# Scores by values as pairs of half-height matmuls into two banks

## The edit

The two banks are filled together. The contraction block `jt` of 128 rows is cut into a lower half (partitions 0 to 63) and an upper half (64 to 127). In the first step every matmul of the block becomes a pair: the lower half into bank 0 and the upper half into bank 1, both with all 128 output rows and 512 columns. After six pairs TensorE waits for the new semaphore `o_halves`, which the last pair raises, one for each of its two matmuls. Then the halves change banks and six more pairs follow. `tp_ready` is raised by the two matmuls of the twelfth pair.

```diff
+        o_halves = sem("o_halves")
...
                 for it in range(2):
                     bank(J["o"].r0 + h, it)
+                lower, upper = slice(0, HALF), slice(HALF, P)
+                for step, halves in ((0, (lower, upper)), (1, (upper, lower))):
+                    if step:
+                        pe.wait_ge(o_halves, 2 * (h + 1))
                     for jt in range(2):
-                        ah, al = A_hi[:, a_block(jt, it), :], A_lo[:, a_block(jt, it), :]
-                        vh, vl = V_hi[:, h % 2, jt, :], V_lo[:, h % 2, jt, :]
-                        nc.tensor.matmul(tp[it][:, :], ah, vh, start=(jt == 0), stop=False)
-                        nc.tensor.matmul(tp[it][:, :], ah, vl, start=False, stop=False)
-                        ins = nc.tensor.matmul(tp[it][:, :], al, vh, start=False, stop=(jt == 1))
-                    ins.then_inc(tp_ready, 1)
+                        for a, v in ((A_hi, V_hi), (A_hi, V_lo), (A_lo, V_hi)):
+                            done_now = jt == 1 and a is A_lo
+                            for it in range(2):
+                                own = halves[it]
+                                ins = nc.tensor.matmul(tp[it][:, :], a[own, a_block(jt, it), :], v[own, h % 2, jt, :],
+                                                       start=(not step and jt == 0 and a is A_hi and v is V_hi),
+                                                       stop=(step == 1 and done_now))
+                                if done_now:
+                                    ins.then_inc(tp_ready if step else o_halves, 1)
```

## The program it belongs to

```python
def step(S, inp):
    q_i, k_i, v_i, c_i, qd_i, kd_i, cd_i = inp
    ...
    o_i = jnp.einsum('bhij,bhjv->bhiv', a_i, v_i) + jnp.einsum('bhid,bhdv->bhiv', qd_i, S)
    S = S * cd_i[..., None] + jnp.einsum('bhcd,bhcv->bhdv', kd_i, v_i)
    return S, o_i
...
o = gla_chunked(qh, kh, vh, g_fwd) \
    + flip_t(gla_chunked(flip_t(qh), flip_t(kh), flip_t(vh), flip_t(g_bwd)))
o = rmsnorm(o, out_norm)
```

## Where the time went without the edit

| | |
|---|---|
| Median of 3 runs | 2192.5 us (2192.49 to 2193.4) |
| The profiled execution | 2192.83 us |
| Its span, first to last instruction | 2191.1 us |
| TensorE busy | 2180.6 us, 10594 matmuls |
| VectorE, ScalarE busy | 1576.4 and 1082.0 us |
| DMA | 414 MB, 189 GB/s on average |

### Its profile

One profiled execution on the slowest core, in us unless ns is written; L12 is line 12 of the kernel. 1 busy time (PEld: TensorE's weight loads), 2 busy tenths in 40 slices (PEclk: granted clock), 3 DMA queues, 4 the chain that ended last, 5 costly groups with the idle time before them and its releaser, 6 DMA issues.

```text
span 2191.1 us, 29025 instructions
## 1 busy us (share of the span) xinstructions
PE 2180.6 (100%) x10594; PEld 1802.4 (82%) x10594; DVE 1576.4 (72%) x2407; ACT 1082.0 (49%) x1369; POOL 19.8 (1%) x41
## 2 busy tenths in 40 slices
PE   9999999999999999999999999999999999999998
PEld 8877888888888888888888888888888888888887
DVE  6898898877776457677778746888455559645875
ACT  5565545544444334444456545555445555543443
POOL 0000000000000000000000000000000000000000
PEclk9999999999999999999999999999999999999999
DMA  8654666666656666666565656666665557666553
GB/s 279 185 165 134 189 190 194 202 194 191 197 190 196 192 192 193 195 193 195 183 223 192 203 150 182 195 189 186 200 181 168 169 163 210 194 192 212 192 194 114
DMA packets 282930, 414.04 MB, mean 189 GB/s; under 512 B 21071, under 2 KB 145883, under 8 KB 282299
## 3 DMA queue, kind: packets, MB, share of 16 engines
q1 hardware_dynamic: 281806, 408.55, 61.2%
q10 hardware_dynamic: 1008, 3.94, 0.5%
HBM read 410.33 MB, written 2.10 MB: 188 GB/s over the span
## 4 chain that ended last, share of the span: by engine, by line
PE 93%; issue 0%; DVE 0%; DVEq 0%; ACT 0%; POOLq 0%; POOL 0%
PE acc L1314 30%; PE acc L1316 30%; PE acc L1315 30%; PE mx L1547 0%; PE mx L1506 0%; PE tp L1362 0%; PE tp L1519 0%; PE tp L1521 0%; PE tp L1520 0%; PE mx L1291 0%; PE mx L1293 0%; PE mx L1292 0%; PE mx L1492 0%; PE tp L1564 0%; PE tp L1400 0%
## 5 line engine op out<-in xcount | busy, mean ns | idle before, releaser
L1698 DVE TENSOR_TENSOR w_lo<-raw,w_hi 128x1024 fp32r<-128x1024 f32 (+1 forms) x769 | 935.0, 1219 | 525.2 <-ACT w_hi L801 521.5
L801 ACT CAST w_hi<-raw 128x1024 fp32r<-128x1024 f32 (+1 forms) x769 | 803.1, 1046 | 914.5 <-PE acc L1316 896.9
L1314 PE MATMUL acc<-w_hi,xa_hi 128*128 128x512 f32 x2228 | 875.7, 393 | 0.0
L1316 PE MATMUL acc<-w_hi,xa_lo 128*128 128x512 f32 x2228 | 867.9, 390 | 0.0
L1315 PE MATMUL acc<-w_lo,xa_hi 128*128 128x512 f32 x2228 | 867.6, 389 | 0.0
L1316 PEld LDWEIGHTS acc<-w_hi,xa_lo 128*128 128x128 f32 x2228 | 418.2, 188 | 87.9
L1314 PEld LDWEIGHTS acc<-w_hi,xa_hi 128*128 128x128 f32 x2228 | 418.4, 188 | 86.1 <-issue 0.2
L1315 PEld LDWEIGHTS acc<-w_lo,xa_hi 128*128 128x128 f32 x2228 | 418.5, 188 | 84.5
L1314 PE MATMUL acc<-w_hi,xb_hi 128*128 128x512 f32 x384 | 149.6, 390 | 0.0
L1316 PE MATMUL acc<-w_hi,xb_lo 128*128 128x512 f32 x384 | 149.5, 389 | 0.0
L1315 PE MATMUL acc<-w_lo,xb_hi 128*128 128x512 f32 x384 | 149.5, 389 | 0.0
(11 more groups left out here) (315 smaller groups left out, 1206.1 us busy)
## 6 DMA issues: line engine op xcount, KB each, us to landing
raw<-in_w_in SPq DMA_DIRECT2D x192, 512.0 KB, 3.8
raw<-in_ffn_w_in SPq DMA_DIRECT2D x352, 256.0 KB, 2.9
raw<-in_gla_w_in SPq DMA_DIRECT2D x95, 512.0 KB, 4.0
raw<-in_ffn_w_out SPq DMA_DIRECT2D x88, 512.0 KB, 3.7
raw<-in_w_in SPq DMA_DIRECT2D x128, 256.0 KB, 3.0
raw<-in_gla_w_out SPq DMA_DIRECT2D x32, 512.0 KB, 4.2
raw<-in_ple_w_gate SPq DMA_DIRECT2D x32, 512.0 KB, 4.0
raw<-in_w_proj_mlstm SPq DMA_DIRECT2D x32, 512.0 KB, 3.7
```

The lines of the kernel that those rows point to most:

```text
L801: nc.scalar.copy(w_hi[:, hl, 0:kc * job.w], raw[:, slot, 0:kc * job.w]).then_inc(hi_ready, 1)
L1314: nc.tensor.matmul(a[t][:, 0:w], xh, hi, start=first, stop=False)
L1316: ins = nc.tensor.matmul(a[t][:, 0:w], xl, hi, start=False, stop=last)
L1698: nc.vector.tensor_tensor(w_lo[:, hl, 0:kc * job.w], raw[:, slot, 0:kc * job.w], w_hi[:, hl, 0:kc * job.w].bitcast(F32), ALU.subtract) \
```

## On the chip

The edit hardly moved the run time (+0.12%).

| | before | after |
|---|---|---|
| median | 2192.72 us | 2195.57 us |
| lowest and highest of 20 runs | 2192.49 to 2194.1 | 2195.1 to 2196.87 |
| ratio of the medians | | 1.0012, 95% interval 1.0007 to 1.0018 |

The kernel is 2.85 us slower, 0.12%, which is inside the 0.2% that counted as no change; the interval lies above 1 all the same, so the small loss is there. The forecast was 2.2 us more. The page's first lines for the kernel after, against the earlier trace rows: span, then busy time, share and instructions of each engine.

The account below looks back on a forecast made before the run. TensorE was taken to bound the kernel, with no room. Streaming 0, wait 1.2, changes of shape 1.0 and bank readers 0 summed to 2.2 us more, giving 2194.8 us; range 2192.8 to 2206.0.

Parts of the forecast that it names:

- pairs overlap: In `gla_output`, both row halves run at once; 2.2 us slower in all, 2194.8 us, chance 0.72.
- The streaming, 0: TensorE in `gla_output`: twelve overlapping pairs take what twelve full matmuls took; 0 us, bounds -0.4 and +10.9.
- rival B: Pairs on TensorE overlap, but each waits for one weight load; 7.5 us in total, 2200.0 us, chance 0.07.
- D: Low ends together: pairs hide 0.4 us fixed cost, wait and shape changes cost least; +0.9 us, within the forecast's 0.72.
- The changes of shape, 1.0: TensorE around the heads' pairs: five more changes of matmul shape at 0.20 each; 1.0 us, bounds 0.5 and 1.3.
- The wait, 1.2: TensorE between sixth and seventh pair waits for its own result: 0.30 a head, 1.2 us for four.
- its upper bound: For the wait half-way: 0.5 a head, 2.0 us, should TensorE see its own event more slowly than ScalarE.
- The banks and their readers, 0: ScalarE and VectorE read both banks later, still in time; costed at nothing.
- the cover of 2.09 us: ScalarE's wait for TensorE before its next cast of weights, taken to absorb the later squares.

Follow-up runs that it names:

- the banks kept: Changed kernel without the change of banks or the wait half-way, the second six pairs repeating the first six's sums; 2194.24 us, 1.0007 of the kernel before.
- The last two experiments: Changed kernel with the second six pairs a granule later, 2196.00 us; then also ScalarE's squares and VectorE's mean a granule later, 2197.94 us.
- two-slot kernel: Changed kernel with each head's second six pairs moved one granule later; 2196.00 us, 1.0014 of the kernel before.

## Afterwards

### Why the prediction came out

The case that held is the forecast's, with a chance of 0.72: pairs overlap. By the steps of its sum:

- *The streaming, 0.* Right. Twelve pairs without a wait cost the heads what twelve half-height matmuls alone cost (both +1.05 us), and one at a time, with the wait, they cost 13.3. That the second half's loads hide beside the running pair is right too: rival B would have shown pairs 0.33 apart, and they step by 0.23. D's gain below nothing (0.009 a step) did not come.
- *The changes of shape, 1.0.* Measured 1.05, in two kernels that have nothing else. The 0.32 us at 173.85, 261.81 and 265.15 are those that the earlier trace rows show between full and 64-row matmuls. That the Trainium skill (TensorEngine Tiling (Array Packing), section Key Properties) lets a change of mode drain the array, and not a change of tile, agrees again: no pair waits for the pair ahead of it, although the halves alternate.
- *The wait, 1.2.* This is the term that was mis-sized: 1.53 us, 0.38 a head instead of 0.30. "ScalarE, which waits for it, starts its squares at 260.69, 0.03 later" was carried over to TensorE, and TensorE starts its load 0.09 behind the end of the pair (172.18 to 172.27), of which 0.02 is the second event. That makes 0.39 + 0.09 + 0.11 - 0.23 = 0.36. The other 0.02 is about what the steps behind a fresh start lose: the four steps behind the eighth pair take 0.922 us at head 0, and 0.907 with the banks kept. The prediction had named this as its upper bound, "should TensorE be slower to see its own event than ScalarE is", and the value lies between the two ends.
- *The banks and their readers, 0.* Right: the cover of 2.09 us shrank to 1.53, and TensorE has no new wait. The last two experiments show how near its edge is: with the banks a granule later ScalarE's wait does come through to TensorE.

The sum with the measured sizes is 1.05 + 1.53 = 2.58 us, all of it seen in the trace. The medians differ by 2.85. Of the other 0.27, 0.07 lies between and behind the heads' stretches in the traces; 0.2 is not located, and is less than the opening moves from one execution to the next. No error in the forecast was hidden by another: one term, the wait, was 0.3 us too small.

### What to carry to other kernels

A 64-row matmul takes as long as a 128-row one here (0.23 us a step for 512 columns), so cutting a full contraction in two gets back exactly what it gives away, and the changes of shape (0.21 each) and every wait for an own result (0.36) are left over. Whether pairs win where a contraction leaves rows of the array empty, no run here shows. Before a wait is moved to a slot that hides it, look at what each reader of the late result has queued behind its own wait: here hiding 0.36 on TensorE cost a further change of shape and 0.21 by way of ScalarE, and moving ScalarE's part out of the way, with VectorE's mean, cost 0.75 by way of VectorE.

### What the hardware showed beside that

- TensorE starts later on its own event than ScalarE does. ScalarE waits for one event, bank 0's, and starts its squares 0.04 us behind the recorded end of that matmul (173.53 + 0.39 = 173.92 to 173.96 here, 36 or 37 ns at each of the four heads). TensorE with one event takes 0.06 (61 to 65 ns behind a pair, 56 to 57 behind a single half-height matmul) and 0.09 with two. The ends of matmuls are modelled in the profile, so only the differences count.
- Matmuls behind a drain step a little slower at first, pairs or not: pairs 0.233 us from 170.85 to 171.78, the full-height ones in the same place before 0.232 from 170.07 to 171.00, against 0.227 in the products.
- In the second slot of the two-slot kernel, at heads 0 to 2, the two matmuls of a pair start 31 to 52 ns apart from the second pair on, and at head 0 their common record grows from 0.42 to 0.45 us, without a longer step; head 3 has 3 to 5 ns. Why is not known.
